# The second layer's SiLU gate: Exp on ScalarE and a reciprocal on VectorE in place of the Silu table

### What is the reference?

```python
def swa_sink_mixer(h, w_in, sinks, w_out):
    proj = h @ w_in
    q, k, v, gate = jnp.split(proj, [D_MODEL, D_MODEL + B_KV_WIDTH, D_MODEL + 2 * B_KV_WIDTH], axis=-1)
    ...
    logits = jnp.einsum('bnqhgd,bnshd->bnhgqs', q, kb) * (B_HEAD_DIM ** -0.5)
    logits = logits - alibi_slopes()[:, :, None, None] * dist
    ...
    p = e / (jnp.sum(e, axis=-1, keepdims=True) + jnp.exp(sink - m))
    out = jnp.einsum('bnhgqs,bnshd->bnqhgd', p.astype(vb.dtype), vb)
    return (out * jax.nn.silu(gate)) @ w_out
```

### What was edited?

The gate was silu(r·g) in one ScalarE instruction per half. Now ScalarE computes exp(-r·g) per half, and VectorE adds 1, takes the reciprocal and multiplies by r·g read from PSUM, three dependent instructions on 128x512. The two table loads around Silu are gone. On ScalarE the first half's exponential goes ahead of `exp_logits(2)`, the second behind `exp_logits(3)`. On VectorE the first half's three instructions go ahead of `late_probs(2)`, the second half's behind `gate_output(1)`, ahead of `scale_values(2)` and `output_low(0)`.

```diff
+            a.activation(neg_rms[:], own_rms[:], ACT.Copy, scale=-1.0)
...
-            def silu_gates(g):
+            def exp_gates(g):
                 act.wait_ge(S.block_used, BLK_G + 4 * g + 4)
-                a.activation(gate_b[:, g * HALF:(g + 1) * HALF], ps[:, g, :], ACT.Silu, scale=own_rms[:])\
-                    .then_inc(S.gb_ready, 1)
+                a.activation(gate_b[:, g * HALF:(g + 1) * HALF], ps[:, g, :], ACT.Exp, scale=neg_rms[:])\
+                    .then_inc(S.gate_exped, 1)
...
+            exp_gates(0)
             exp_logits(2)
             exp_logits(3)
-            a.preload_act_table_set("silu_and_others")
-            silu_gates(0)
-            silu_gates(1)
+            exp_gates(1)
...
-            a.preload_act_table_set("natural_log_exp_and_others")
...
+            def gates_by_half(g):
+
+                c = slice(g * HALF, (g + 1) * HALF)
+                dve.wait_ge(S.gate_exped, g + 1)
+                v.tensor_scalar(gate_b[:, c], gate_b[:, c], 1.0, None, ALU.add).then_inc(S.gate_step, 1)
+                dve.wait_ge(S.gate_step, 2 * g + 1)
+                v.reciprocal(gate_b[:, c], gate_b[:, c]).then_inc(S.gate_step, 1)
+                dve.wait_ge(S.gate_step, 2 * g + 2)
+                v.scalar_tensor_tensor(gate_b[:, c], ps[:, g, :], own_rms[:], gate_b[:, c], ALU.mult, ALU.mult)\
+                    .then_inc(S.gb_ready, 1)
...
             late_low_part(BLK_OUT_B + 6)
             late_low_part(BLK_OUT_B + 7)
+            gates_by_half(0)
             late_probs(2)
             scale_values(0)
+            gate_output(0)
             sums(1)
             late_probs(3)
             inverse_sums(1)
-            gate_output(0)
             scale_values(1)
+            gate_output(1)
+            gates_by_half(1)
             scale_values(2)
-            gate_output(1)
             output_low(0)
+            gate_output(2)
             scale_values(3)
-            gate_output(2)
             output_low(1)
```

More of the change, by code:

```diff
@@ L131, in build @@
     q_rms = sb("q_rms", [P, 1])
+    neg_rms = sb("neg_rms", [P, 1])
     neg_max = sb("neg_max", [P, QH])
@@ L275, in build @@
         halo_y_step
-        kb_ready kb_turned kb_swapped vb_scaled vb_turned vb_ready qb_ready qb_turned q_dim_ready gb_ready
+        kb_ready kb_turned kb_swapped vb_scaled vb_turned vb_ready qb_ready qb_turned q_dim_ready gate_exped gate_step gb_ready
         logits_even logits_done biased max_part max_ready sink_shifted sink_exped exped sum_ready inverse_ready
```

### What does the profiler show before the change?

The page is one execution under the profiler, slowest core; times in us unless marked ns, Lnnn a source line. Parts: engine busy times, 40 slices in busy tenths (PEclk is TensorE's granted clock), DMA queues, the critical chain, the costliest instruction groups (busy, mean ns, idle before and its releaser), DMA issues.

```text
span 375.2 us, 6157 instructions; the slowest of 8 cores (372.3 to 375.2 us)
## 1 busy us (share of the span) xinstructions
PE 355.5 (95%) x2042; PEld 292.3 (78%) x2042; DVE 266.3 (71%) x468; ACT 201.3 (54%) x318; POOL 51.1 (14%) x33
## 2 busy tenths in 40 slices
PE   5996999999979999999999999999999999999893
PEld 5685698988868888888988888898887775587672
DVE  1699488978593957769595876977468737798633
ACT  3892666735634462654447265456185338676921
POOL 2133215005000500310050032220000010000000
PEclk9999799999997999999999999999999999999999
DMA  6995082311110501131040113112406999950001
GB/s 152 340 333 196 2 238 71 114 57 58 56 58 1 168 3 56 57 113 58 0 153 18 56 59 112 56 58 82 145 2 189 308 329 273 318 210 2 1 2 56
DMA packets 12015, 42.73 MB, mean 114 GB/s; under 512 B 1248, under 2 KB 1520, under 8 KB 11856
## 3 DMA queue, kind: packets, MB, share of 16 engines
q1 hardware_dynamic: 11232, 39.35, 32.8%
q0 software_dynamic: 752, 2.99, 3.0%
HBM read 41.81 MB, written 0.52 MB: 113 GB/s over the span
## 4 chain that ended last, share of the span: by engine, by line
PE 70%; DVE 13%; issue 7%; ACT 6%; DMA 2%; SPq 1%; DVEq 1%; ACTq 0%
PE ps L463 14%; PE ps L464 13%; PE ps L465 13%; PE ps L487 6%; PE ps L748 4%; PE ps L520 3%; PE ps L488 3%; DMA x_raw<-x_t 2%; DVE acc L1262 2%; PE ps L538 2%; DVE run L1381 1%; PE ps L784 1%; PE ps L474 1%; PE ps L510 1%; DVE h L1266 1%
## 5 line engine op out<-in xcount | busy, mean ns | idle before, releaser
L463 PE MATMUL ps<-h,w_hi 128*128 128x512 f32 x224 | 91.3, 408 | 0.0
L464 PE MATMUL ps<-h,w_hi 128*128 128x512 f32 x224 | 88.1, 393 | 0.0
L465 PE MATMUL ps<-h,w_lo 128*128 128x512 f32 x224 | 88.0, 393 | 0.0
L442 POOL TENSOR_TENSOR w_lo<-raw,w_hi 128x1024 fp32r<-128x1024 f32 x16 | 40.9, 2560 | 178.1 <-ACT w_hi L920 178.1
L465 PEld LDWEIGHTS ps<-h,w_lo 128*128 128x128 f32 x224 | 42.6, 190 | 9.3
L463 PEld LDWEIGHTS ps<-h,w_hi 128*128 128x128 f32 x224 | 42.7, 191 | 9.0 <-issue 0.5
L464 PEld LDWEIGHTS ps<-h,w_hi 128*128 128x128 f32 x224 | 42.7, 191 | 8.6 <-issue 0.5
L487 PE MATMUL ps<-h,w_hi 128*128 128x384 f32 x128 | 40.6, 382 | 2.2 <-DVE v_dim L1417 2.2
L920 ACT CAST w_hi<-raw 128x1024 fp32r<-128x1024 f32 x34 | 35.2, 1039 | 1.5 <-PE ps L465 1.5
L488 PE MATMUL ps<-h,w_lo 128*128 128x192 f32 x128 | 33.0, 258 | 0.0
L487 PEld LDWEIGHTS ps<-h,w_hi 128*128 128x128 f32 x128 | 25.1, 196 | 3.0 <-issue 2.8
(11 more groups left out here) (264 smaller groups left out, 688.6 us busy)
## 6 DMA issues: line engine op xcount, KB each, us to landing
raw<-weights SPq DMA_DIRECT2D x38, 512.0 KB, 3.5
w_q<-weights SPq DMA_DIRECT2D x4, 1024.0 KB, 11.2
x_raw<-x_t SPq DMA_DIRECT2D x7, 512.0 KB, 11.8
raw<-weights SPq DMA_DIRECT2D x1, 2048.0 KB, 10.8
w_gate_late<-weights SPq DMA_DIRECT2D x1, 2048.0 KB, 23.7
w_out<-weights SPq DMA_DIRECT2D x1, 2048.0 KB, 30.1
w_q<-weights SPq DMA_DIRECT2D x1, 2048.0 KB, 15.0
raw<-weights SPq DMA_DIRECT2D x1, 1024.0 KB, 13.9
```

The costliest lines, as they stand in the source:

```text
L442: pool.tensor_tensor(lo, raw[:, n % RAW_SLOTS], hi.bitcast(F32), ALU.subtract).then_inc(S.w_lo_pool, 1)
L463: pe.matmul(dst, w[0], v[0], start=start, stop=False)
L464: pe.matmul(dst, w[0], v[1], start=False, stop=False)
L465: return pe.matmul(dst, w[1], v[0], start=False, stop=stop)
```

### How long did it take before?

| what | value |
|---|---|
| time, median of 2 runs | 396.02 us (392.69 to 399.35) |
| the profiled execution's own time | 376.72 us |
| its span, core 0 | 375.2 us |
| busy share: PE, DVE, ACT | 95%, 71%, 54% |
| chain that ended last: PE, DVE, issue, ACT | 70%, 13%, 7%, 6% |
| DVE: last two weight splits (L1575) | start 349.14, take 2.37 us together |
| DVE: first `late_probs` (L1643) | starts 352.52, after 1.01 us idle |
| DVE: first gate product (L1661) | starts 355.35, after 0.48 us idle |
| ACT: Silu of both halves (L1186) | starts 354.49, 1.27 us together |
| ACT: second table load (L1228) | starts 364.38, 1.28 us |
| PE: last matmul of the gate's second half | starts 351.10 |

### What happened to the run time?

Run time went up by 2.2%.

The changed kernel takes 402.68 us in the median of 11 runs (383.84 to 419.78), the kernel before 392.79 in the median of 10. The ratio is 1.0225, 95% interval 1.0127 to 1.0322: slower beyond doubt, but not beyond doubt by over 2%. Many executions of both kernels have one die at a lower granted clock and take some 16 us longer; the ratio leaves them out, and the profiled executions, 376.72 us before and 385.43 us after, are free of it.

What follows compares the result with a forecast made beforehand. The output projection sets the end and would wait for VectorE's second gate half: 8.2 us later start plus 2.3 us for TensorE's lower clock gives 406.5 us, 2.6% slower, in a range of 399 to 410.

Steps and rivals of the forecast that it cites:

- The size of the reciprocal: VectorE's gate: 6.3 ns per element, estimated from small operations, so about 3.3 us for 512 elements.
- VectorE would become the bound of the stretch: Before the output projection: the added work lies on VectorE, and the projection waits for the gate's second half there.
- The shift of the projection's start: Output projection's first matmul: from 357.68 to near 365.9 us, 8.2 us later than before.
- the half's length: One half of the gate on VectorE: reciprocal about 3.3 us, add and product about 0.7 each, 5.0 with waits.
- the steps between the halves: VectorE between gate halves: probabilities' copy, scaling, first product, second copy, sums, scaling, second product; 3.6 us, from 356.5 to 360.1.
- those from the second half to the projection: Two short instructions behind the gate's second half, which ends near 365.1; projection starts near 365.9.
- The clock's loss: Start of the output projection: 3 to 6 us at the 1.2 GHz level cost 1.5 to 3 us more.
- the one wait of over 5 us: TensorE ahead of the output projection: idle over 5 us, so the projection should start at the 1.2 GHz level.
- The gain from the table load: ScalarE ahead of the gate: the 1.28 us table load leaves the chain; the second load was off it already.
- The sum: Whole kernel: 8.2 us for the later projection start plus 2.3 for the clock, giving 406.5 us, 2.6% slower.
- The rival: VectorE's reciprocal streams at 0.7 us, its extra 44 ns fixed; a half costs 2.4, time 399 us; within 2%: chance 0.28.

### Why was the prediction right?

The main cause of the slowdown is the reciprocal on VectorE. One of 128x512 takes 3.35 us, two lie in series ahead of the output projection on an engine that has almost no slack there, and with another addition of 1 (0.43 us) in the place of each, the projection came 5.8 us earlier. The loss is placed by two lengths, medians of the 8 cores in one profiled execution of each kernel: the distance from the start of the gate's last matmul to the projection's first, and the projection's duration from its first matmul to the start of its last. Together they are the stretch, which grew by 9.2 us, from 17.85 to 27.07. The parts are:

| part | us | shown by |
|---|---|---|
| two reciprocals, beyond an addition's 0.43 each | 5.8 | distance 13.83 against 8.00 with additions in their place |
| VectorE's remaining time for the gate, 0.43 us for each reciprocal included | 1.8 | distance 8.00 against 6.24 with no gate work on VectorE |
| TensorE's lower clock in the projection | 1.9 | projection 13.24 us against 11.30 with TensorE kept busy |
| no table load, new order | -0.3 | distance 6.24 against 6.57 before |

Point by point:

- The size of the reciprocal was the step on which all hung, and it held: 6.3 ns an element, from the difference between a reciprocal of 8 elements (198 ns) and an operation on one (154 ns), gave 3.3 us for 512 and measured 3.35. So close a hit was in part luck: the 44 ns lie between two different operations, and 10 ns of fixed cost among them would have made the estimate some 0.7 us less. The page "VectorE: DVE Perf Modes" of the Trainium skill, section "First, the fixed hardware budget", describes the reciprocal as an iterative divide with a repeat count of 8; its "Specifications" put the clock at 0.96 GHz, by which 8 cycles an element would be an estimated 4.3 us for 512. The measured 3.35 us agrees that it is several cycles an element, but it is fewer than 8, and the measurement decides.
- That VectorE would become the bound of the stretch was right. On the slowest core it is busy 2.88 of the 3 us from 361 to 364, in which TensorE is busy 0.00, and TensorE's wait of 4.54 us ends with VectorE's low part of the first group's product, which stands behind the second half of the gate.
- The shift of the projection's start was put at 8.2 us and measured 7.3 (13.83 - 6.57). The mis-sized term is the half's length: 5.0 us was forecast and it is 4.66, from 351.08 to 355.74, mostly because the addition was taken at 0.7 us and takes 0.42. Both halves make 0.7 of the 0.9. On the same core the steps between the halves took 3.1 us where 3.6 was forecast, and those from the second half to the projection 1.1 where 0.8 was.
- The clock's loss was put at 1.5 to 3 us and is 1.94 us. The mechanism was as said in the main: TensorE has little to do, the granted clock goes to 0.50 (the 1.2 GHz level), and the projection starts at 0.43 us a matmul. But the one wait of over 5 us that the prediction put ahead of the projection was 4.3 to 4.6 us, and on all 8 cores the clock had fallen 1 to 2 us before it began, among short matmuls; on the slowest core they stood behind waits of 2.10 and 0.56 us. When extra matmuls keep TensorE busy through these waits the clock stays at 1.00. The page "TensorE: Matmul & The Clock Gate" of the Trainium skill, section "What's actually happening", says that the throttled state is the default and activity releases it. The run with TensorE kept busy, at 1.00 on all 8 cores, agrees.
- The gain from the table load was 0.3 us where it was measured alone. The prediction said that the table load leaves the chain and gave it no term of its own in the sum, as the start was counted along VectorE. The chain of the kernel before shows the load with 1.28 us; with the gate work on VectorE left out and no load, the stretch got only 0.3 us shorter. The gate's first exponential (0.59 us of the chain) now stands ahead of the softmax's, and the path through the last probabilities was next: VectorE had waited only 0.48 us for the gate before.
- The sum was 10.5 us, and the stretch grew by 9.2. The ratio of 1.0225 is 8.5 us on the 376.72 of the profiled kernel before (0.0225 x 376.72), and the profiled execution took 8.7 us longer. The 10.5 us were 2.6% of 396.02. The forecast of slower by over 2% is met by the ratio, not by its whole interval.

The rival, a reciprocal that streams at 0.7 us with 44 ns of fixed cost, is ruled out by the 3.35 us that one of 128x512 took.

### What carries over to other kernels?

Price an operation by its rate, not by its kind: two rows of it at different sizes show whether its time grows with the elements. One beside a plain operation of a size near it, when both last 0.2 us, only hints at it, as here. Here a table load of 1.28 us was cheaper than one reciprocal of 128x512, 3.35 us; a reciprocal belongs on small tiles, such as the sums of a softmax. A cost on the chain of waits is worth at most its lead over the next chain, so look for that one before counting a removal at its full length. And where TensorE comes into dense work out of waits such as these, of 2 us and more among short matmuls, a half clock can come on top of the price of the wait: here it was 1.9 us.

### What did the runs show of the hardware?

- The reciprocal's cost grows with its elements: 199 ns for 8 and 3354 ns for 512, which is 6.3 ns for each further one. The addition of a constant took 421 ns for 512 from SBUF to SBUF, less than the 749 ns of a scaled sum of two tensors.
- The granted clock fell behind a shorter wait than I had expected. With an addition in the place of each reciprocal TensorE waited 2.05 to 2.09 us ahead of the projection. On five cores of eight the projection then began at 0.50, on two it fell 0.8 and 1.0 us after dense matmuls had begun, and that cost 1.5 us (projection 12.84 against 11.30). On one core, with a wait of 2.09 us, it did not fall. With a wait of 0.37 us (slowest core without the gate work on VectorE) and with 0.90 us behind dense matmuls it stayed at 1.00. What separates the one core from the seven wasn't tried.
